# A decoder step: stick-breaking attention scanned per 512-key unit, and one ScalarE order changed

## The diff under test

The pieces of a stick-breaking block are now taken nearest keys first. Each piece is scanned and multiplied by itself as soon as it is evicted; the scan of a farther piece starts one column early, at the product that the piece before left there. A piece's transposes wait for that piece alone. In the ScalarE loop, the copy of the transposed unit `g - 3` is put ahead of the exponentials of unit `g - 1`, which concern the softmax heads.

```diff
-        UNITS = [(t, qb, c) for t in range(NP2) for qb in range(TT) for c in range(qb // 4 + 1)]
+        UNITS = [(t, qb, c) for t in range(NP2) for qb in range(TT)
+                 for c in (range(qb // 4 + 1) if t < WT else reversed(range(qb // 4 + 1)))]
...
+        def opens(u):
+            return u == 0 or UNITS[u - 1][0:2] != UNITS[u][0:2]
+
+        def closes(u):
+            return u == NU - 1 or UNITS[u + 1][0:2] != UNITS[u][0:2]
...
         def halves(u):
             t, qb, c = UNITS[u]
+            if t >= WT:
+                return 2 * (u % 4), 2 * (u % 4) + 1
...
             def break_stick(u):
 
-                x = step_of(u) - WT * TT
-                nk = (x % TT + 1) * P
+                t, qb, c = UNITS[u]
+                x, n = step_of(u) - WT * TT, width(u)
+                at = SEQ - (qb + 1) * P + 512 * c
+                many = n if opens(u) else n + 1
                 dve.wait_ge(b_z, u - HALF_U + 1)
                 for hd in range(2):
-                    left = stick[:, x % 2 * 2 + hd, SEQ - nk:SEQ][:, ::-1]
-                    V.tensor_tensor_scan(left, left, ones[:].to_broadcast([P, nk]), 1.0, ALU.mult, ALU.mult).then_inc(b_s, 1)
+                    left = stick[:, x % 2 * 2 + hd, at:at + many][:, ::-1]
+                    V.tensor_tensor_scan(left, left, ones[:].to_broadcast([P, many]), 1.0, ALU.mult, ALU.mult).then_inc(b_s, 1)
                 for hd in range(2):
-                    dve.wait_ge(b_s, 2 * x + hd + 1)
-                    w = probs_of(u, hd)
-                    last = V.tensor_tensor(w, w, stick[:, x % 2 * 2 + hd, SEQ - nk + 1:SEQ + 1], ALU.mult)
+                    dve.wait_ge(b_s, 2 * (u - HALF_U) + hd + 1)
+                    w = pr[:, halves(u)[hd], 0:n]
+                    last = V.tensor_tensor(w, w, stick[:, x % 2 * 2 + hd, at + 1:at + n + 1], ALU.mult)
                 last.then_inc(b_w, 1)
...
-                if HALF_U < g <= NU and ends(g - 1):
+                if HALF_U < g <= NU:
                     break_stick(g - 1)
...
-                A.activation(pr[:, a:b + 1:b - a, 0:n], score_bank(u)[:, :, 0:n], ACT.Sigmoid)
-                if c == 0 and x >= 2:
-                    act.wait_ge(b_w, x - 1)
+                A.activation(pr[:, a:b + 1, 0:n], score_bank(u)[:, :, 0:n], ACT.Sigmoid)
+                if opens(u) and x >= 2:
+                    act.wait_ge(b_w, max(v for v in range(u) if step_of(v) == step_of(u) - 2) - HALF_U + 1)
...
+                if LAG <= g < NU + LAG:
+                    take_turned(g - LAG)
                 if 1 <= g <= HALF_U and ends(g - 1):
                     exponentials(g - 1)
-                if LAG <= g < NU + LAG:
-                    take_turned(g - LAG)
...
-                    pe.wait_ge(b_w, step_of(u) - WT * TT + 1)
+                    pe.wait_ge(b_w, u - HALF_U + 1)
...
-                                                start=kb == 0, stop=kb == qb)
+                                                start=opens(u) and b == 0, stop=closes(u) and b == width(u) // P - 1)
```

More of the change, by code:

```diff
@@ L466, in tile_done @@
             return JOB[NCH * tile_no(kind, x) + NCH - 1] + 1
-        HALVES = [u for u in range(NU) if UNITS[u][1] % 4 == 3 and ends(u)]
+        HALVES = [u for u in range(NU) if UNITS[u][1] % 4 == 3 and closes(u)]
         LO_AT = {u + V_LAG + 1: n for n, u in enumerate(HALVES)}
@@ L2024, in values @@
                     pe.wait_ge(t_e, 2 * TURN["v", t] + 2)
-                if qb % 4 == 0 and c == 0:
+                if qb % 4 == 0 and opens(u):
                     if t or qb:
```

## The program it belongs to

```python
def stick_breaking_attention(q, k, v, qpos, kpos):
    ...
        z = jnp.einsum('bqhd,bkhd->bhqk', qb, k, preferred_element_type=jnp.float32) * scale
        mask = kpos[None, :] < qp[:, None]
        log_fail = jnp.where(mask, jax.nn.log_sigmoid(-z), 0.0)
        tail = lax.cumsum(log_fail, axis=3, reverse=True) - log_fail
        w = jnp.where(mask, jnp.exp(jax.nn.log_sigmoid(z) + tail), 0.0)
        return jnp.einsum('bhqk,bkhd->bqhd', w.astype(v.dtype), v)
```

## Baseline

| what | before |
|---|---|
| device time, median (lowest, highest) | 1551.62 us (1549.88, 1554.25) |
| the profiled execution: its time, and its span in the trace | 1554.13 us, 1552.5 us |
| TensorE matmul busy | 1462.7 us (94%) |
| VectorE busy | 837.4 us (54%) |
| ScalarE busy | 404.1 us (26%) |
| chain that ended last, by engine | PE 80%, DVE 10%, issue 3%, ACT 3% |

### Profiler output for the unedited kernel

How to read it: one execution, slowest core, us unless ns; L and a number is a source line. 1 busy time by engine, 2 the same in 40 slices (tenths; PEclk the granted TensorE clock), 3 DMA queues, 4 the chain that set the end, 5 groups by cost and what they waited for, 6 DMA issues and landing times.

```text
span 1552.5 us, 25588 instructions
## 1 busy us (share of the span) xinstructions
PE 1462.7 (94%) x9800; PEld 1312.1 (85%) x9800; DVE 837.4 (54%) x1273; ACT 404.1 (26%) x729; POOL 78.2 (5%) x111
## 2 busy tenths in 40 slices
PE   6999999799998999599899999999999999999996
PEld 3878787566565877499899999999999999999996
DVE  3306787994555564644754544445444454544566
ACT  2212434353544575624341210010000000010011
POOL 0333000000000000002210000000000000000013
PEclk9899999999999999899999999999999999999998
DMA  9865863763872111431211111111112111111122
GB/s 342 261 216 163 236 189 102 223 188 122 271 227 90 34 38 45 171 110 41 69 41 41 39 39 58 55 41 48 33 41 68 41 44 34 58 55 41 34 78 96
DMA packets 178111, 159.99 MB, mean 103 GB/s; under 512 B 12267, under 2 KB 158327, under 8 KB 178018
## 3 DMA queue, kind: packets, MB, share of 16 engines
q1 hardware_dynamic: 145412, 141.15, 28.7%
q10 hardware_dynamic: 30566, 17.50, 3.9%
q0 software_dynamic: 2048, 0.20, 0.2%
HBM read 142.25 MB, written 13.79 MB: 101 GB/s over the span
## 4 chain that ended last, share of the span: by engine, by line
PE 80%; DVE 10%; issue 3%; ACT 3%; SPq 2%; DMA 2%; ACTq 0%; DVEq 0%
PE ps L2185 43%; PE ps L1933 13%; PE ps L2136 5%; PE ps L2016 3%; PE ps L1994 3%; PE ps L2297 2%; PE ps L2034 2%; DVE stick L945 1%; PE ps L2048 1%; PE ps L1856 1%; DVE k_page L855 1%; PE ps L2236 1%; DVE pr L924 1%; SPq L610 1%; DVE pr L949 1%
## 5 line engine op out<-in xcount | busy, mean ns | idle before, releaser
L2185 PE MATMUL ps<-acts_lo,w_hi 128*128 128x344 f32 x1008 | 213.9, 320 | 0.0
L2185 PE MATMUL ps<-acts_hi,w_hi 128*128 128x344 f32 x1008 | 213.8, 320 | 0.0
L2185 PE MATMUL ps<-acts_hi,w_lo 128*128 128x344 f32 x1008 | 212.8, 319 | 0.0
L1933 PE MATMUL ps<-acts_hi,w_hi 128*128 128x344 f32 (+1 forms) x552 | 186.1, 337 | 6.5 <-DVE w_lo L813 2.9
L1160 DVE CAST w_hi<-w_raw 128x1024 fp32r<-128x1024 f32 x72 | 49.7, 690 | 239.4 <-PE ps L2185 227.7
L1933 PE MATMUL ps<-acts_lo,w_hi 128*128 128x344 f32 (+1 forms) x552 | 178.8, 324 | 0.0
L1933 PE MATMUL ps<-acts_hi,w_lo 128*128 128x344 f32 (+1 forms) x552 | 178.8, 324 | 0.0
L2185 PEld LDWEIGHTS ps<-acts_lo,w_hi 128*128 128x128 f32 x1008 | 170.6, 189 | 0.0
L2185 PEld LDWEIGHTS ps<-acts_hi,w_hi 128*128 128x128 f32 x1008 | 169.7, 188 | 0.0
L2185 PEld LDWEIGHTS ps<-acts_hi,w_lo 128*128 128x128 f32 x1008 | 167.9, 188 | 0.0
L1933 PEld LDWEIGHTS ps<-acts_hi,w_hi 128*128 128x128 f32 (+1 forms) x552 | 103.9, 188 | 24.1 <-issue 16.6
(11 more groups left out here) (334 smaller groups left out, 2398.1 us busy)
## 6 DMA issues: line engine op xcount, KB each, us to landing
w_ada<-in_w_ada SPq DMA_DIRECT2D x12, 2048.0 KB, 8.9
w_raw<-in_w_up SPq DMA_DIRECT2D x44, 512.0 KB, 3.8
k_page<-in_cache_fox_k SPq DMA_DIRECT2D x64, 192.0 KB, 3.0
k_page<-in_cache_sb_k SPq DMA_DIRECT2D x64, 192.0 KB, 2.9
k_page<-in_cache_fox_v SPq DMA_DIRECT2D x64, 192.0 KB, 2.9
k_page<-in_cache_sb_v SPq DMA_DIRECT2D x64, 192.0 KB, 3.6
w_raw<-in_w_in ACTq DMA_DIRECT2D x15, 512.0 KB, 5.5
w_raw<-in_w_down SPq DMA_DIRECT2D x16, 384.0 KB, 3.4
```

Of the source, the lines that this page charges most:

```text
L1933: last = nc.tensor.matmul(bank[0:cols, 0:CH], w[:, n % 2, k, 0:cols], a[:, k, c * CH:(c + 1) * CH], start=k == 0 and w is w_hi and a is ac ...
L2185: last = nc.tensor.matmul(proj_ps[half][:, c, 0:CH], w[:, half, k], a[:, k, c * CH:(c + 1) * CH], start=k == 0 and w is w_hi and a is hi, ...
```

## Forecast, written ahead of the run

TensorE was taken to bound most of the kernel, VectorE the last blocks after the change. Returns of 15 to 16 us, some 3 us of clock and 3 us, about 21 us, gave 1531 us, range 1521 to 1542 us.

## Timing with the edit

The kernel now needs 1.2% less time.

The changed kernel takes 1531.4 us (median of four runs, 1528.68 to 1534.76), against 1551.19 us before (median of four, 1549.88 to 1554.25). The ratio is 0.9875, with a 95% interval of 0.9859 to 0.9891: 1.25% faster, 19.8 us by the medians. The two profiled executions have spans of 1552.5 and 1533.2 us, 19.3 us apart.

What follows compares the result with a forecast made beforehand.

Steps and rivals of the forecast that it cites:

- TensorE waits for products of a block's far end until both of its pieces are scanned: Stick-breaking half: transposes wait five times for VectorE's products, 22.4 us in all; the first piece would go a turn earlier.
- VectorE becomes the limit in the last blocks: Last blocks: VectorE, busy 16.94 of 23 us, becomes the limit; its idle stretch of 7.77 us shrinks too.
- 15 to 16 of the 22.4 us that TensorE waits for products, and 3 us of clock, come back: Stick-breaking half: 15 to 16 us of waits return, and some 3 us from no lower granted clock after them.
- 3 of the 10.3 us that TensorE waits for ScalarE's copies come back: Softmax half, transposes of keys or values: 3 of 10.3 us return; otherwise TensorE would wait there for something else.
- VectorE's load at 255 to 295 us: Softmax half: VectorE busy 37.90 of 40 us in one stretch, so TensorE would wait there for something else.
- The rival: Softmax half: held exponentials delay normalised weights about 1 us in 24 blocks; near 1558 us; slower by over 0.3%: chance 0.05.
- The sum of 21 us: Whole kernel: the returned waits and clock of both halves, about 21 us; what follows the loop moves up with it.

## Looking back

### Why the prediction was right, and where two of its terms were off

**What made the kernel faster.** Two separate waits of TensorE went away. With the stick-breaking units scanned piece by piece alone, the kernel took 1540.17 us against 1552.6 (ratio 0.9915); with ScalarE's copy put ahead of the exponentials alone, 1546.42 us (0.9950). Within their intervals they add up to the measured 0.9875 (1531.4 us against 1551.19). The main part is the first: TensorE's waits for stick-breaking products fell from 22.4 to 2.3 us.

**TensorE waits for products of a block's far end until both of its pieces are scanned: right.** When the transposes were made to wait for the whole block again and the rest of the change was kept, those waits rose from 2.3 to 8.5 us, and the last blocks took 3.6 us longer. The rest of the gain of the stick-breaking half, some 8 of 11.7 us, did not need the finer wait. It is put down to VectorE doing half of the block while the other half is still being scored, which no run tests by itself. On this the Trainium skill, page "Perfetto Trace Analysis", section "Optimizing Scalar/DVE Operations", says: "If Scalar/Vector aren't saturated, but are causing bubbles on other engines, breaking up instructions may allow work to be completed sooner." The traces agree: VectorE was busy 54% of the span, and 72 shorter scans in place of 48 cost 3.8 us of VectorE in all, and with the stick-breaking part alone, finer wait included, the kernel was 0.85% faster, some 13 us.

**VectorE becomes the limit in the last blocks: right for most of the stretch.** Its work there stayed at 32 us, while its idle time fell from 14.2 to 6.1 us; the stretch shrank by 8.6 us. Of the 6.1 us, 2.95 are a wait for ScalarE, which was busy for 7.04 of 7.10 us there.

**15 to 16 of the 22.4 us that TensorE waits for products, and 3 us of clock, come back: too much.** The traces give 11.7 us for the stick-breaking half: 3.0 up to the last dense tile and 8.6 behind it. The step that failed was to count each wait of TensorE as nearly all gain. The two long waits in the last blocks were 15 us, but the stretch could not become shorter than VectorE's 32 us of work: 14.2 us of idle time were all it had to give up, and it gave up 8.0. The granted clock of the stretch rose from 0.85 to 0.91; how much of the 8.6 us that is can't be told apart. TensorE stands still there for 7.1 us in another place instead, for ten loads of 512 KB that may start only when the last dense tile is done. That wait itself is not what limits: with the loads cut to an eighth it vanished, other waits of 5.3 us took its place, and the kernel took 1533.7 us, no less than with it.

**3 of the 10.3 us that TensorE waits for ScalarE's copies come back: too little.** The traces give 6.5 us between the fifth unit and the end of the softmax half, and the order alone 0.50% (4.7 to 10.7 us). I had taken VectorE's load at 255 to 295 us for the whole half. In that stretch the reading held: the longest wait, 4.89 us, gave nothing back, because TensorE waited for VectorE's work instead. The step failed at 351.7 to 354.8 us. VectorE was busy there too, for 3.13 of the 3.20 us from 351.5 us, but TensorE needed none of that work; it needed the copy, which stood behind exponentials that waited for VectorE's maxima. That wait was 3.05 us long and cost 5.7 us (the unit took 15.14 us, then 9.44), because TensorE came out of it at a lower clock: 0.66 over the next 8.3 us, against 1.00 without the wait, and eight transposes took 1.97 us instead of 1.09. The Trainium skill, page "TensorE: Matmul & The Clock Gate", section "What's actually happening", gives two levels, 1.2 GHz after idling and 2.4 GHz when busy; the trace agrees in kind, since behind the wait matmuls of 344 columns began 0.29 us apart until 360.3 us and 0.16 us apart from then on, so that 0.66 is the mean over both.

**The rival did happen, at a small size.** I had named as the way to a slower kernel that the exponentials, held behind the copy, would delay the normalised weights by 1 us in each of 24 blocks. TensorE's waits for normalised weights rose from 3.9 to 7.1 us: 3.2 us, not 24. Before, the exponentials stood 23.3 us, in ten waits, for VectorE's maxima, time in which a copy put ahead of them costs nothing; that this kept the delay small was not tested.

The sum of 21 us against the measured 19.8 is right partly because one term was too large and the other too small. That was luck. In the two profiled executions another 3.2 us of the difference lie in the first four units, behind a wait of VectorE for the load of a query row that ends before any changed instruction has run. Without them the traces account for 16.1 us, a little under the 16.9 to 21.9 us that the interval of the ratio allows, so a part of them may be lasting; what causes them stays open, for the two kernels with the long first units are just those without the new stick-breaking part.

### What to carry to other kernels

Before counting a wait as gain, sum the busy time of the engine that is waited for over the same stretch: the stretch can't become shorter than that work. Here 14.2 us of idle time stood against waits of 15, and 8.6 us came back. Look for copies that free a bank and stand in program order behind work that waits for something else; moving them ahead costs no instruction. A short stall of TensorE should be priced with the slower work behind it and with what would take its place: here one of 3.05 us cost 5.7, and one of 4.89 us nothing.

### What the runs showed of the hardware

A stall of 3.05 us was followed by a granted clock of 0.66 over 8.3 us, while one of 2.25 us in the last blocks was followed by eight transposes in 1.07 us, the time they take at full clock. The length of a stall alone doesn't tell: one of 1.45 us at 179.1 us, in the kernel before, was followed by a clock of 0.72 between 180 and 185 us. And VectorE's wait for the load of one query row at the start of the loop, which ends before any changed instruction has run, took 3.1 to 3.7 us in four profiles and 6.5 and 7.3 us in two; the first four units took 23.9 to 24.0 us in the four and 27.1 to 27.8 us in the two.
